# Up projection of the first MLP as three float32r products, with steps and slot ring reordered

### Which function is being tuned?

```python
def gated_deltanet(h, w_in, conv_w, a_log, dt_bias, norm_w, w_out):
    ...
    proj = h @ w_in
    qkv = jax.nn.silu(causal_depthwise_conv(proj[..., :DN_CONV_DIM], conv_w))
    ...
    q = l2norm(qkv[..., :DN_QK].reshape(b, s, DN_HEADS, DN_DK)) * (DN_DK ** -0.5)
    k = l2norm(qkv[..., DN_QK:2 * DN_QK].reshape(b, s, DN_HEADS, DN_DK))
    ...
    sol = lax.linalg.triangular_solve(a_mat, rhs, left_side=True, lower=True, unit_diagonal=True)
    ...
    _, o = lax.scan(step, state0, xs)
    ...
    o = rmsnorm(o, norm_w) * jax.nn.silu(z.reshape(b, s, DN_HEADS, DN_DV).astype(jnp.float32))
    return o.reshape(b, s, DN_V).astype(h.dtype) @ w_out

def reference(x, p, ...):
    h = x
    for i in range(DEPTH):
        hn = rmsnorm(h, norm_mix[i])
        mix = gated_deltanet(...) if i % 2 == 0 else swa_sinks(...)
        h = h + mix
        hn = rmsnorm(h, norm_mlp[i])
        h = h + jnp.square(jax.nn.relu(hn @ mlp_w_up[i])) @ mlp_w_down[i]
        gate = jax.nn.sigmoid(rmsnorm(h, norm_ple[i]) @ ple_w_gate[i])
        h = h + (p[i] @ ple_w_proj[i]) * gate
    return rmsnorm(h, norm_final)
```

### What was edited?

The 14 up pieces of groups 1 to 7 of layer 0's MLP become three float32r products. ScalarE copies a piece rounded into one of two new buffers (wHi), VectorE subtracts it from the first three quarters of the columns and GpSimd from the last, and the low part is written over the piece in its own slot (lowRaw and lowMore name the slots as float32r). The normed tokens X are split once into XH and XL. Beside that, the ring begins one piece earlier and takes slots 0 and 1 sooner, one piece more is asked for ahead of step 7's block transfers, and the small bias transfers are issued later in the stream. In the DeltaNet's first steps, four projection units that stood ahead of step 0 become fills of it, and tanh, taps and silu of heads 0 and 1 change places; in all steps VectorE's block inverses are issued by side and the scaling of the values comes ahead of the tail. In short (few lines of context):

```diff
@@ -95,14 +95,15 @@
-RING = [TAPS_K_SLOT] + PARTS_SLOTS + [TAPS_V_SLOT, 1, 2, 3, 4] + LAST_SLOTS + [0]
+FIRST_RING = N_MLP[0] - 1
+RING = [TAPS_K_SLOT] + PARTS_SLOTS + [0, 1, TAPS_V_SLOT, 2, 3, 4] + LAST_SLOTS
     for n in range(N_END):
-        slot.append(n % RAW_DN if n < FIRST_WIDE else RING[(n - FIRST_WIDE) % RAW])
+        slot.append(n % RAW_DN if n < FIRST_RING else RING[(n - FIRST_RING) % RAW])
         earlier = [m for m in range(n) if slot[m] == slot[n]]
@@ -133,6 +134,9 @@
         h = sb("h", [P, D])
+        with ExitStack() as same_place:
+            lowRaw = same_place.enter_context(nc.sbuf_tensor("lowRaw", [P, RAW_DN, PW], F32R))
         wRaw = sb("wRaw", [P, RAW_DN, PW])
@@ -736,7 +740,7 @@
-        STEP_LOADS = [RAW_DN] + [2 * i + 3 for i in range(1, HEADS_A + 1)]
+        STEP_LOADS = [RAW_DN] + [2 * i + 3 for i in range(1, HEADS_A)] + [FIRST_RING + 1]
@@ -1014,6 +1018,8 @@
                     pe.wait_ge(vs_tok, a - 1)
+                elif a:
+                    pe.wait_ge(low_ok, a)
                 k = kF[a % 3]
@@ -1111,6 +1117,8 @@
             solve(0)
+            if i == 0:
+                fill(13)
             if a is not None:
@@ -1188,23 +1196,28 @@
                 c_.activation(decT, t4(bank[BY]), ACT.Exp).then_inc(dec_ok, 1)
-            if c is not None:
+            if c == 0:
+                tanh_z_act(act, c)
+                tanh_v_act(act, c)
+                tanh_q_act(act, c)
+            elif c is not None:
                 tanh_v_act(act, c)
                 pp_act(act, 1)
+            if a == 0:
+                tanh_k_act(act, p)
+                split_hi_act(act, a + 2, K_)
+                taps_v_act(act, a)
+                squares_k_act(act, p)
+                taps_q_act(act, a)
+                split_hi_act(act, a + 1, V_)
+                return
             if a is not None and a + 2 < HEADS_A:
                 split_hi_act(act, a + 2, K_)
-            if a == 0:
-
-                taps_v_act(act, a)
-                tanh_k_act(act, p)
-                split_hi_act(act, a + 1, V_)
-                taps_q_act(act, a)
-                squares_k_act(act, p)
-                return
             if a == 1:
@@ -1307,6 +1320,13 @@
+            def scaled_values():
+                if c is None:
+                    return
+                dve.wait_ge(vtr_done, c + 1)
+                dve.wait_ge(vs_ok, c + 1)
+                tt(vSc[:, c % 2], t4(bank[BZ]), bc(kScale[:, c % 2, :]), ALU.mult).then_inc(vs_tok, 1)
             lb, xt, xm = lowBlk[0:NB], blk[0:NB, 1], blk[0:NB, 0]
@@ -1365,6 +1385,8 @@
                 tt(kDec[a % 3], t4(bank[BW]), bc(gate[:, a, ED_, :]), ALU.mult).then_inc(kd_ok, 1)
+            if a == 0:
+                silu_k_dve(dve, p)
             if b:
@@ -1378,7 +1400,10 @@
                 silu_q_dve(dve, c)
-                gate_z_dve(dve, c)
+                if c:
+                    gate_z_dve(dve, c)
+                else:
+                    silu_v_dve(dve, c)
             masked(0)
@@ -1409,33 +1434,34 @@
                 grown(0)
-                if c is not None:
+                if c:
                     silu_v_dve(dve, c)
                 solved(2)
-                if a == 0:
-                    silu_k_dve(dve, p)
                 pairs_inverse()
                 grown(1)
+                blocks_inverse(4, sides=(0,))
                 residual(3)
-                blocks_inverse(4)
+                blocks_inverse(4, sides=(1,))
                 masked(2)
+                if a == 0:
+                    gate_z_dve(dve, a)
                 solved(3)
                     silu_k_dve(dve, p)
-                blocks_inverse(8)
+                blocks_inverse(8, sides=(0,))
                 grown(2)
                 advance(3)
+                blocks_inverse(8, sides=(1,))
                 blocks_out()
+                scaled_values()
                 if p is not None:
             tail(0)
-            if c is not None:
-                dve.wait_ge(vtr_done, c + 1)
-                dve.wait_ge(vs_ok, c + 1)
-                tt(vSc[:, c % 2], t4(bank[BZ]), bc(kScale[:, c % 2, :]), ALU.mult).then_inc(vs_tok, 1)
+            if a == HEADS_A - 1:
+                scaled_values()
             tail(1)
@@ -1460,12 +1486,14 @@
                 g.tensor_tensor(rq, nrmQ[:, 1:2], minusHalf[:, 0:1], ALU.pow).then_inc(rq_ok, 1)
+            if p == 1:
+                gA_pool(pool, p)
             if a is not None and a + 2 < HEADS_A:
                     conv_k_pool(pool, p)
-                gA_pool(pool, p)
+                    gA_pool(pool, p)
                 split_lo_pool(pool, a + 1, V_)
@@ -1492,7 +1520,7 @@
-        FILLS = {0: (0, 0, 4, 0, 0, 0, 0, 0, 0, 0, 4, 8, None), 1: (2, 2, 11, 2, 1, 1, 2, 2, 1, 2, 2, 2, None),
+        FILLS = {0: (2, 0, 4, 0, 0, 0, 0, 0, 0, 0, 4, 8, None, 2), 1: (2, 2, 11, 2, 1, 1, 2, 2, 1, 2, 2, 2, None),
                  HEADS_A - 1: (1, 1, 1, 1, 1, 1, 1, 1, 2, 2, 4, None, None), HEADS_A: (0, 0, 0) + 9 * (1,) + (2,),
@@ -1507,8 +1535,7 @@
             keys_tr_pe(pe, 0)
-            project_pe(pe, 2 * KT + 4, AHEAD * KT)
-            done = [AHEAD * KT, 0]
+            done = [2 * KT + 4, 0]
             for i, (b, c, a, p) in enumerate(steps()):
@@ -1561,6 +1588,8 @@
         dn_mem.close()
+        with ExitStack() as same_place:
+            lowMore = [same_place.enter_context(nc.sbuf_tensor(f"lowRawMore{i}", [P, PW], F32R)) for i in range(RAW_MORE)]
         more.append(sb("wRawMore", [P, RAW_MORE, PW]))
@@ -1603,6 +1632,50 @@
+        with ExitStack() as up_mem:
+            wHi = up_mem.enter_context(nc.sbuf_tensor("wHi", [P, 2, PW], F32R))
+            XH = up_mem.enter_context(nc.sbuf_tensor("XH", [P, KT, P], F32R))
+            XL = up_mem.enter_context(nc.sbuf_tensor("XL", [P, KT, P], F32R))
+        PARTED = len(SPLITS)
+        LO = 3 * S
+        def up_index(g, half):
+            return 2 * (g - 1) + half
+        def low_raw(n):
+            slot = RAW_SLOT[n]
+            return lowRaw[:, slot, :] if slot < RAW_DN else lowMore[slot - RAW_DN][:]
+        def up_hi_act(act, g, half):
+            n, j = up_piece(0, g, half), up_index(g, half)
+            landed(act, n)
+            if j >= 2:
+                half_done(act, up_piece(0, g - 1, half), 1)
+            for c in range(2):
+                last = nc.scalar.copy(wHi[:, j % 2, c * D:(c + 1) * D], raw(n)[:, c * D:(c + 1) * D])
+            last.then_inc(part_hi, 1)
+        def up_lo_dve(dve, g, half):
+            n, j = up_piece(0, g, half), up_index(g, half)
+            dve.wait_ge(part_hi, PARTED + j + 1)
+            nc.vector.tensor_tensor(low_raw(n)[:, 0:LO], raw(n)[:, 0:LO], wHi[:, j % 2, 0:LO].bitcast(F32), ALU.subtract).then_inc(part_lo, 1)
+        def up_lo_pool(pool, g, half):
+            n, j = up_piece(0, g, half), up_index(g, half)
+            pool.wait_ge(part_hi, PARTED + j + 1)
+            nc.gpsimd.tensor_tensor(low_raw(n)[:, LO:], raw(n)[:, LO:], wHi[:, j % 2, LO:].bitcast(F32), ALU.subtract).then_inc(part_lo2, 1)
+        def x_hi_act(act):
+            act.wait_ge(nx_dve, 4)
+            act.drain()
+            nc.scalar.copy(XH[:], X[:]).then_inc(x_hi, 1)
+        def x_lo_dve(dve):
+            dve.wait_ge(x_hi, KT + 1)
+            nc.vector.tensor_tensor(XL[:], X[:], XH[:].bitcast(F32), ALU.subtract).then_inc(x_lo, 1)
@@ -1733,6 +1806,16 @@
                     normed(pe, u, k)
+                if i == 0 and g:
+                    j = up_index(g, half)
+                    if j == 0 and kk == 0:
+                        pe.wait_ge(x_lo, KT + 1)
+                    if kk == 0:
+                        pe.wait_ge(part_lo, PARTED + j + 1)
+                    if kk == LO // S:
+                        pe.wait_ge(part_lo2, PARTED + j + 1)
+                    mm = product(bank[UP[g % 2]], XH[:, k, :], XL[:, k, :], wHi[:, j % 2, cols(kk)], low_raw(n)[:, cols(kk)], k == 0, k == KT - 1)
+                    continue
                 if u == U_HALVES:
@@ -1796,8 +1879,12 @@
                 else:
+                    if g + 1 < GROUPS:
+                        up_lo_dve(dve, g + 1, 0)
                     hid_free(dve, i, g)
                     nc.vector.tensor_scalar(hid[:, g % 2, :], bank[UP[g % 2]], 0.0, None, ALU.max).then_inc(hid_ok, 1)
+                    if g + 1 < GROUPS:
+                        up_lo_dve(dve, g + 1, 1)
@@ -1806,6 +1893,9 @@
                 else:
+                    if g + 1 < GROUPS:
+                        up_hi_act(act, g + 1, 0)
+                        up_hi_act(act, g + 1, 1)
                     y_free(act, i, g)
@@ -2071,7 +2161,7 @@
-            sp.wait_ge(res_ok, 2)
+            sp.wait_ge(tile_done, 2 * up_piece(0, GROUPS - 1, 1) + 2)
             sp.dma_start(kvBias[:], kv_bias.to_broadcast([P, KVW])).then_inc(late_in, 16)
@@ -2106,7 +2196,7 @@
             for n in range(FIRST_WIDE + DN_WIDE, N_END):
-                if n == FIRST_WIDE + RAW:
```

(6 more changed lines are left out.)

### Where does the old version spend its time?

How to read it: one execution, slowest core, us unless ns; L and a number is a source line. 1 busy time by engine, 2 the same in 40 slices (tenths; PEclk the granted TensorE clock), 3 DMA queues, 4 the chain that set the end, 5 groups by cost and what they waited for, 6 DMA issues and landing times.

```text
span 578.6 us, 8048 instructions; the slowest of 8 cores (568.5 to 578.6 us)
## 1 busy us (share of the span) xinstructions
PE 512.5 (89%) x2896; PEld 314.5 (54%) x2896; DVE 242.9 (42%) x623; ACT 157.4 (27%) x408; POOL 153.8 (27%) x214
## 2 busy tenths in 40 slices
PE   0897689989898989898999999999998968999982
PEld 0546578777877777776664444444443323444431
DVE  0655638786868695868343000000022352100133
ACT  4656333443525252514111000000012042000022
POOL 3448518474747372734001000000002000000000
PEclk9999787999898989999989999999999988999977
DMA  7920152515151414242999999999999999999920
GB/s 168 286 89 21 42 148 68 176 24 168 24 167 23 120 56 109 78 138 76 277 311 339 347 260 298 339 339 334 325 335 339 329 322 320 326 327 346 338 94 18
DMA packets 58454, 119.23 MB, mean 206 GB/s; under 512 B 26096, under 2 KB 30576, under 8 KB 58416
## 3 DMA queue, kind: packets, MB, share of 16 engines
q1 hardware_dynamic: 58416, 118.73, 66.0%
HBM read 115.57 MB, written 3.15 MB: 205 GB/s over the span
## 4 chain that ended last, share of the span: by engine, by line
issue 52%; PE 23%; DVE 11%; DMA 3%; POOL 3%; POOLq 3%; DVEq 2%; ACT 1%; SPq 0%; ACTq 0%
PE psum L191 5%; DVE terms L1342 4%; PE psum L227 3%; PE psum L229 3%; PE psum L228 3%; DVEq L1344 2%; DMA lowBlk<-low_blocks 1%; PE psum L990 1%; PE psum L1085 1%; PE psum L999 1%; DVE blk L1346 1%; PE psum L1062 1%; DVE half L1346 1%; PE psum L975 1%; PE psum L1103 1%
## 5 line engine op out<-in xcount | busy, mean ns | idle before, releaser
L191 PE MATMUL psum<-wRawMore,X 128*128 128x512 f32 (+1 forms) x280 | 106.1, 618 | 0.0
L1664 POOL TENSOR_TENSOR rs<-ms,small 128x1 f32<-128x1 f32 (+1 forms) x6 | 3.3, 547 | 257.7 <-DVE ms L1657 257.7
L191 PEld LDWEIGHTS psum<-wRawMore,X 128*128 128x128 f32 (+1 forms) x280 | 39.3, 169 | 51.6 <-issue 50.6
L191 PE MATMUL psum<-wRawMore,Y 128*64 128x512 f32 (+1 forms) x184 | 59.4, 594 | 0.0
L227 PE MATMUL psum<-aH,wHL 128*128 128x512 f32 x104 | 47.0, 451 | 5.0 <-DVE zF L918 5.0
L861 POOL TENSOR_TENSOR tapsV<-tapsV 128x511 f32<-128x511 f32 (+2 forms) x24 | 40.4, 1696 | 24.3 <-ACT tapsV L834 23.2
L1800 DVE TENSOR_SCALAR hid<-psum 128x512 f32<-128x512 f32 x8 | 5.5, 692 | 92.3 <-PE psum L191 92.3
L861 POOL TENSOR_TENSOR tapsK<-tapsK 128x511 f32<-128x511 f32 (+2 forms) x24 | 31.0, 1305 | 48.1 <-ACT tapsK L834 47.0
L191 PE MATMUL psum<-aQ,wRaw 128*128 128x132 f32 (+1 forms) x256 | 42.7, 323 | 0.0
L191 PEld LDWEIGHTS psum<-wRawMore,Y 128*64 128x64 f32 (+1 forms) x184 | 24.4, 160 | 32.0 <-issue 30.2
L229 PE MATMUL psum<-aL,wHL 128*128 128x512 f32 x104 | 41.7, 401 | 0.0
(11 more groups left out here) (282 smaller groups left out, 847.8 us busy)
## 6 DMA issues: line engine op xcount, KB each, us to landing
wRawMore<-in_panels SPq DMA_DIRECT2D x122, 512.0 KB, 17.0
wRaw<-in_panels SPq DMA_DIRECT2D x86, 512.0 KB, 12.1
work<-in_x SPq DMA_DIRECT2D x4, 512.0 KB, 7.2
low_blocks<-work SPq DMA_DIRECT2D x8, 256.0 KB, 2.4
xScaled<-inv_blocks SPq DMA_DIRECT2D x16, 64.0 KB, 2.7
inv<-inv_blocks SPq DMA_DIRECT2D x16, 64.0 KB, 2.7
inv_blocks<-blk SPq DMA_DIRECT2D x16, 32.0 KB, 2.6
h<-in_x_own SPq DMA_DIRECT2D x1, 512.0 KB, 4.8
```

The source lines that it names most:

```text
L191: return nc.tensor.matmul(o, x, w, start=first, stop=last)
```

### How long did it take before?

| | us |
|---|---|
| time, median of 3 runs (580.57 to 581.6) | 581.09 |
| the profiled execution's own time | 580.26 |
| its span, slowest core (core 4) | 578.6 |
| the spans of its eight cores | 568.5 to 578.6 |
| TensorE matmul busy | 512.5 (89%) |
| VectorE, ScalarE, GpSimd busy | 242.9, 157.4, 153.8 |

### Did it help?

Change in run time: -2.9%.

The changed kernel takes 566.41 us (median of 4 runs, 565.3 to 567.23) against 581.35 us before (4 runs, of which three at 580.57 to 581.6). The ratio is 0.9713, 95% interval 0.9629 to 0.9797. It counts in the fourth run before, of 589.09 us; against the median of the other three, 581.09 us, the gain is 14.7 us or 2.5%. The cores of one die sometimes run at a lower granted clock, which lengthens a run by some per cent, and the ratios leave such runs out. In the profiled runs the slowest core's span went from 578.6 to 564.7 us, the mean of the eight spans from 572.9 to 559.7 us.

What follows compares the result with a forecast made beforehand. It took TensorE to set the pace in the first MLP, with the weight stream limiting the gain. Terms: 9.6 - 0.7 + 4 = 13 us, giving 568.2 us, between 562.5 and 575 us.

Steps and rivals of the forecast that it cites:

- The split removes some 9.6 us of TensorE: First MLP: 56 matmuls, each 0.17 us shorter as three float32r products, take 9.6 us from TensorE.
- the split work stays hidden: First MLP: splits of about 2.3 us ACT, 1.7 DVE, 1.4 POOL a piece hide behind some 13 us of TensorE.
- The 0.5 to 1 us expected at the first split: First MLP: the first split, behind the split of X, may cost TensorE 0.5 to 1 us.
- The DeltaNet gains 4 us.: DeltaNet steps 0 and 1: reordering and moved units gain 4 us of 10; nothing counted for the other steps.
- two waits of TensorE in steps 0 and 1: DeltaNet: 3.5 us for silu of the keys, 5.0 us for the z gate, then some 1.5 us at half clock.
- the strongest way to the other side: Loads delay step 7's block transfers, VectorE's chain slows each DeltaNet step about 2 us; ends at 583 us; slower given 0.08.
- The stream of weights leaves 11 us of room at the end of the second MLP.: Second MLP: last piece lands near 541 us, TensorE finishes it at 554.6 us; about 11 us of room.
- So a gain of 13 us just fits.: Whole kernel: with the room and the stream starting earlier, a gain of 13 us just fits.
- 3 to 6 us for this: Stream of weights: earlier ring and the piece asked for ahead of step 7 start it some 3 to 6 us earlier.

### Why was the prediction right in the time, and where its steps missed?

The forecast was 568.2 us; 566.41 us was measured. The main cause of the gain is the split of the up projection's weights: the first MLP, where TensorE sets the pace, takes 105.1 us instead of 114.7 us on every core, and 114.7 us again when the split alone is taken out. The second cause is that the new orders of the DeltaNet shorten it by about 10 us: from 311.8 to 301.9 us with the early loads (the two pieces of weights that are now asked for ahead of step 7's block transfers) in both kernels, and from 308.3 to 296.2 us (the six cores without the lower clock) without them in either. The early loads cost 3.6 us of this in step 8, and they are what lets the split's gain reach the end. Alone, none of it is worth much: the split alone changed the time by 0.42% (interval 0.24 to 0.59%), the split with the early loads and the new ring by 0.6%, all but the split by 0.35% (interval -0.24 to 0.94%), and the whole by 2.87%, or 2.5% without the one long run before.

The forecast gain of 13 us is close to that of the mean span, 13.2 us. The slowest core gained more, since before it ran its end stage at a lower clock, and the forecast did not speak of that stage.

- *The split removes some 9.6 us of TensorE (56 times 0.17 us, which is 9.5), and the split work stays hidden.* Right: 9.5 us. A plain matmul took 0.86 us and three float32r products 0.69 us, in both kernels. The Trainium skill, FP8 and Floating Point Precision, section "TensorE Precision Notes", has a float32 matmul make four passes through the array; this fits, as 0.86 us is 3.7 times the 0.23 us of one float32r product. The low parts were longer than estimated (DVE 1.75 to 2.2 us, POOL 2.8 us) and still hidden in a group of 13 us. The 0.5 to 1 us expected at the first split did not appear.
- *The DeltaNet gains 4 us.* The net was 3.8 us, but this step came out by cancellation, and the same DeltaNet code scatters by 2 to 3 us from profile to profile. The step named two waits of TensorE in steps 0 and 1 as the source and put all other steps at nothing. One wait (3.5 us) went, the other (5.0 us) stayed at 4.85 us with another releaser. Up to the end of step 1 the gain was 6.5 us, 4.0 of them in step 1; before, on the slowest core, some ten microseconds of that step ran at half clock, behind a wait of 1.6 us. Steps 3 to 6 became 6.3 us shorter: once a step TensorE had waited 2.2 us for the grown inverse, which the new order of VectorE turned into waits of 0.7 and 0.8 us, and the granted clock in such a step rose from 0.94 to 1.00 (core 1). With the scaling of the values alone moved back, they were 7.1 us longer again; the order of the block inverses by side was not undone by itself. Against this, step 7 grew by 3.6 us and step 8 by 3.6 us. The early loads, whose cost in the DeltaNet the sum put at nothing, account for step 8: with them undone it took 19.2 us again for 22.8 us. So the strongest way to the other side, the block transfers that wait behind the loads, was real in its mechanism, at 3.6 us, and wrong in its sum, since the other part of it, steps slower by 2 us each, did not come: the DeltaNet's steps got faster on the whole.
- *The stream of weights leaves 11 us of room at the end of the second MLP.* This is the step that failed, by the size of its term. Before, the last piece of the second MLP landed only 3.9 to 6.8 us ahead of its use on the eight cores, 5.5 us on the average. The 11 us came from an end of the stream at 553 us, read from a DMA share of 0.58 over five microseconds as if all stopped at once, less four times 3.1 us. But the share falls slowly, from 0.89 at 549 us to 0.14 at 555 us on that core. Its last transfer landed at 556.5 us, and the last piece of the second MLP, issued by 526.3 us, at 545.9 us and not at 541, for a use at 552.7 us. With the split alone, which asks for 9.5 us of room, attention grew by 2.1 us and the second MLP by 5.1 us, so only 2.3 us were kept. There the last piece also landed 3.1 us later, counted from the end of the DeltaNet (241.3 us for 238.2 us), which makes up the 5.5 us. What delayed the stream by these 3.1 us stays open. The bias transfers, issued some 100 us later than before with the split, were left out altogether; in attention VectorE waited 14.7 us for them on one core, and TensorE 3.3 us behind it.
- *So a gain of 13 us just fits.* It held, though with the wrong room, because the early loads give the stream a lead of two pieces: in the changed kernel the last piece of the second MLP landed 233.7 us after the end of the DeltaNet, 4.5 us earlier than before, and 8.8 us earlier than with the two loads put back. Without them attention and the second MLP took 7.8 us more together. The prediction had 3 to 6 us for this. That the room, put 5 us too high, did not sink the sum was in part luck: what was left of it was 0 to 2.9 us. What the DeltaNet gains moves the stream as well, since most of the loads are issued behind its step 7; what the first MLP gains does not, and has to be paid from the lead.

### What carries over to other kernels?

Behind a stage that feeds a saturated stream, time saved on an engine was kept here only as far as the stream's lead reached. Measure the lead piece by piece (the landing against the time of use), on every core, since it was 3.9 us on one and 6.8 us on another, and not from where the DMA share drops. A gain ahead of the point where the stream is started was kept, one behind it needed an earlier start, and the earlier start had its own price for the small transfers that then queued behind the large ones. A term that came out right as a net sum should still be cut into steps: here 11.5 us gained and 7.8 us given back looked like a small and harmless 3.8. And a shorter wait of TensorE should be looked at together with the granted clock behind it, which in step 6 of core 1 held more of the gain than the wait did.

### What did the runs show of the hardware that was not expected?

- A transfer of 64 KB queued behind 4 MB of pieces on the same queue was read back only 4.9 us after its issue began, and TensorE waited 0.7 to 3.2 us for it on the eight cores; with two pieces less in front it was read back after 2.2 us (core 6), and TensorE waited 0.8 and 0.3 us on two cores, and not at all on the others. The Trainium skill, DMA: Bandwidth & Descriptors, section "Queues, rings and completion order", has each DMA engine take descriptors in ring order; the two traces agree.
- A wait of TensorE costs more than its length. After the 3.24 us wait in step 8, at the lower clock of 1.2 GHz, four matmul records took 3.62 us instead of 1.88 us. Step 8 grew by 3.6 us on the average, where the waits were 0.7 to 3.2 us, 2.2 us on the average.
- The sum of the waits does not tell the clock. In a step of the DeltaNet with one wait of 2.16 us the granted clock averaged 0.94 (core 1 before), in one with waits of 0.67 and 0.79 us it was 1.00 (core 1 after).
- GpSimd's subtraction of 128x512 into float32r took 2.8 us in the first MLP, in place over its source, and 1.28 us in the DeltaNet, into another buffer; two in a row took 5.59 us, so it is not the record alone. DVE's beside it took 1.75 or 2.2 us. Which of the two differences (in place, or the busy neighbour) does it was not tried.
